# Constant matmuls on TensorE ahead of the level matmuls and of each wait for masked scores, in the three later parts of a hybrid decoder step

## The chip, the cores and the metric

The kernel runs on one core of one Trainium2 chip. The metric is the device time of the program in microseconds (us), the median of the runs. PE is TensorE, DVE is VectorE, ACT is ScalarE, POOL is GpSimd and SP is SyncE; PE's weight loads (PEld) are listed apart from its matmuls.

## What is computed

One decoder layer for 1,024 prompt tokens and 8 sample tokens, all in float32. A normalised input goes through one combined projection. From it come a windowed attention (16 query heads over 4 key heads) and a gated linear attention (GLA, 4 heads, a matrix state of 128 by 256 for each). Both are gated and added, projected and added to the input. Then comes PEER: for each token 8 heads choose 16 experts each out of 16,384, and the layer gathers for every (token, expert) pair one row of `peer_u` and one of `peer_v`, 1,024 numbers each:

```
def peer(h, ...):
    s = einsum(q, peer_subkeys);  eidx, g = top-16 over pairs, softmax
    act = gelu(einsum('thkd,td->thk', peer_u[eidx], x))
    return einsum('thk,thkd->td', g * act, peer_v[eidx])
```

The GLA part that matters here, for a chunk of tokens with decays b: the scores are q·k weighed with exp(b_t - b_s) below the diagonal, the output is scores @ v + (q exp(b)) @ S, and the state becomes exp(b_last) S + (k exp(b_last - b))ᵀ @ v.

## The kernel before, in words

The prompt is cut into four parts of two tiles of 128 tokens (`CH`, line 12). Each part passes projection, attention, GLA, gates, output projection, and routing. Part 0 does so alone. While parts 1, 2 and 3 (the three later parts) do so, all engines also work on the PEER rows of the tiles that are routed already: POOL gathers one row for each of 128 tokens at a time (512 KB) into a ring of 20 places and up to 6 spare ones (`pool_quad`, line 744, issue on L788), DVE multiplies the u rows with the tokens and sums (L1586), ACT makes the weights and diagonal matrices (L1298, L1307), and PE adds most v rows into PSUM as diag @ row, two matmuls of 512 columns a row (`pe_quad`, L972); DVE adds the other v rows (L1639). Line 774 makes POOL wait, before it gathers into a place, until the row that was there has been used. Two u rows and two v rows are a step (a quad). The last two tiles' PEER (from about 2,830 us on) has no layer work beside it.

The order is written out at build time: `stages` (line 209) gives each stage of a part a weight, `marks` (line 226) turns it into a quad number, and each engine's program calls `beside(stage)` to emit the quads that are due before that stage. `BY_PE` and `rows_by_pe` (lines 315 to 338) say how many v rows go to PE in a stage. Every engine runs its own list in order, so a wait of PE holds all quads that stand behind it.

A part's GLA consists of four units, one a head, each over two tiles j = 0, 1. For unit n:

- DVE (`factors`, line 2021) makes the decayed keys and queries; its last instruction, L2033, signals `k_ready`.
- PE (`recurrence`, line 1172) waits for `k_ready` (line 1176), and makes for each tile two banks of four level matmuls (L1185), then transposes keys (L1189). After the quads due at ("gla", n, 2) it takes a bank for each tile (line 1195), waits for the masked scores `sc_ready` (line 1196), multiplies them with v (L1197), adds query @ state (L1201, which for tile 1 needs the state that DVE updated with tile 0), and makes the state's increment (L1204). Then come the quads of ("gla", n, 4) and the unit "ga" of the combined projection (L1055), and the quads of the next unit.
- DVE (`recurrence`, line 2035) masks the level banks (L2042), sums them into the scores (L2045, signals `sc_ready`), gates (L2019), updates the state (L2054), and makes the differences for the next unit (L2002, L2003), with u and v rows between these.

PSUM: four banks are handed out in turn (`bank_turns`, line 437); `room` (line 600) waits until the bank's last user has emptied it. `cst` (line 488) is a constant tile of 538 columns; its first 128 are the identity `ident`.

Of the kernel before, what the change touches and what calls it, by code (L numbers as in the profile page):

```python
# [173 lines left out]
def pair_jobs(c):  # L174

    return [(t, min(2, CH[c] - t), P) for t in range(0, CH[c], 2)] + ([(ST, 1, NS)] if c == SC else [])


def gla_units(c):

    return [(h, t, n) for h in range(HB) for t, n, R in pair_jobs(c) if R == P]


def ga_after(c, n):

    h, t, k = gla_units(c)[n]
    return h if t + k == CH[c] else None
# [16 lines left out]
def together(c):  # L204

    return ("between", 0) == mixer_order(c)[-1]
# [240 lines left out]
def build(nc, a, o):  # L447
# [6 lines left out]
    with ctx:  # L454
        def sb(name, shape, dt=fp32):
            return ctx.enter_context(nc.sbuf_tensor(name, shape, dt))

        def sem(name):
            return ctx.enter_context(nc.semaphore(name))
# [28 lines left out]
        cst = sb("cst", [P, C_END])  # L488
# [34 lines left out]
        ident = cst[:, C_ID:C_ID + P]  # L523
# [20 lines left out]
        def recurrence_room(c):  # L544

            a0 = ringb if together(c) else arena
            gates0 = 5 * D if together(c) else 0
            Y = a0[:, gates0:gates0 + HB * CM].rearrange("p (h t) -> p h t", h=HB)
            Tt = a0[:, gates0 + HB * CM:gates0 + 2 * HB * CM].rearrange("p (h t) -> p h t", h=HB)
            E = a0[:, 0:8 * 256].rearrange("p (l t) -> p l t", l=8)  # L550
            Qd = a0[:, 8 * 256:16 * 256].rearrange("p (l t) -> p l t", l=8)
            E0 = [bTb[:, HB * CM + i * 256:HB * CM + (i + 1) * 256] for i in range(2)]
            M1 = (ringb[:, 8 * D:9 * D] if together(c) else Pbb[:, 0:D]).rearrange("p (l t) -> p l t", l=8)
            return Y, Tt, E, Qd, E0, M1
# [41 lines left out]
        def B(key):  # L596

            return bank[bank_of[key]]

        def room(pe, key):  # L600

            before = bank_before[key]
            if before is not None:
                pe.wait_ge(evac[owner[before]].sem, evac[owner[before]].at(before))
            return B(key)

        def emptied(eng, key):

            eng.wait_ge(evac[owner[key]].sem, evac[owner[key]].at(key))
# [40 lines left out]
        k_ready = Signal(sem("k_ready"), gk)  # L650
# [382 lines left out]
        def pe_program(pe):  # L1033
            mm, tr = nc.tensor.matmul, nc.tensor.transpose
# [12 lines left out]
            def token_major(c, kind, u, p):  # L1047
                p0, n, R = p
                w = wring[:, (c * NU + UNITS.index((kind, u))) % WR, :, :]
                key = (kind, c, u, p0)  # L1050
                ps = room(pe, key)
                for i in range(n):
                    lo = CH[c] * P if R == NS else (p0 + i) * P
                    for k in range(KC):
                        last = mm(ps[0:R, i * UC:(i + 1) * UC], nT[:, k, lo:lo + R], w[:, k, :], start=(k == 0), stop=(k == KC - 1))  # L1055
                last.then_inc(full.sem, full.did(key))

            def unit(c, kind, u):
                weights(c, kind, u)
                for p in pair_jobs(c):  # L1060
                    token_major(c, kind, u, p)

            def turn(key, t, R, g):
                ps = room(pe, key)
                for i in range(4):
                    k = 4 * g + i
                    last = tr(ps[:, i * R:(i + 1) * R], oa[0:R, t, k * P:(k + 1) * P], ident[0:R, 0:R])  # L1067
                last.then_inc(full.sem, full.did(key))

            pe.wait_ge(d_cst, 32)  # L1070
            for c in CC:
                CT, NQ = CH[c] * P, 4 * CH[c]
                wide = CT + (NS if c == SC else 0)
                _, _, E, Qd, E0, _ = recurrence_room(c)

                def beside(*point):
                    if c:
                        quads(MARKS[c][point])

                beside("norm", 0)  # L1080
                for t, R in tiles_of(c):
                    pe.wait_ge(n_tok.sem, n_tok.at((c, t)))
                    for g in range(2):
                        turn(("nT", c, t, g), t, R, g)
                for t, R in tiles_of(c):
                    emptied(pe, ("nT", c, t, 1))
                for b in range(FMB):
# [3 lines left out]
                    ps = room(pe, ("fm", c, b))  # L1091
# [80 lines left out]
                def recurrence(n):  # L1172
                    h, t0, nt = gla_units(c)[n]
                    emptied(pe, ("vb", c, h if together(c) else 3, pair_jobs(c)[-1][0]))
                    beside("gla", n, 0)
                    pe.wait_ge(k_ready.sem, k_ready.at((c, n)))
                    for j in range(nt):
                        col = slice(j * P, (j + 1) * P)
                        tok = slice((t0 + j) * P, (t0 + j + 1) * P)
                        for g in range(2):  # L1180
                            ps = room(pe, ("L", c, n, j, g))
                            for i in range(4):
                                l = 4 * g + i
                                kk, qq = (E[:, l, col], Qd[:, 1 + l, col]) if l < LV else (kbT[:, h, tok], qbT[:, h, tok])
                                last = mm(ps[:, i * P:(i + 1) * P], kk, qq, start=True, stop=True)  # L1185
                            last.then_inc(full.sem, full.did(("L", c, n, j, g)))
                    ps = room(pe, ("kdT", c, n))
                    for j in range(nt):
                        last = tr(ps[:, j * P:(j + 1) * P], E[:, 7, j * P:(j + 1) * P], ident)  # L1189
                    last.then_inc(full.sem, full.did(("kdT", c, n)))  # L1190
                    beside("gla", n, 2)
                    emptied(pe, ("kdT", c, n))
                    for j in range(nt):
                        v = vog[:, t0 + j, h * DV:(h + 1) * DV]
                        ps = room(pe, ("og", c, n, j))
                        pe.wait_ge(sc_ready.sem, sc_ready.at((c, n, j)))
                        mm(ps[:, 0:DV], scT[:, j, :], v, start=True, stop=False)  # L1197
                        if before:
                            emptied(pe, ("st", *before[-1]))
                        before.append((c, n, j))  # L1200
                        mm(ps[:, 0:DV], Qd[:, 0, j * P:(j + 1) * P], state[:, h, :], start=False, stop=True)\  # L1201
                            .then_inc(full.sem, full.did(("og", c, n, j)))
                        ps = room(pe, ("st", c, n, j))
                        mm(ps[:, 0:DV], kdTok[:, j, :], v, start=True, stop=True)\  # L1204
                            .then_inc(full.sem, full.did(("st", c, n, j)))
                    if ga_after(c, n) is not None and not together(c):
                        beside("gla", n, 4)
                        unit(c, "ga", ga_after(c, n))

                for what, n in mixer_order(c):  # L1210
                    if what == "at":
                        attention(n)
                    if what == "sat":
                        pe_sample_attention(pe, n)
                    if what == "between":
                        between()
                    if (what, n) == ("gate", 0):
                        gate_scores()
                    if what == "gla":
                        recurrence(n)  # L1220
                    if what == "ga":
                        unit(c, "ga", n)
# [8 lines left out]
                for t, R in tiles_of(c):  # L1231
                    for g in range(2):
                        turn(("uT", c, t, g), t, R, g)
# [7 lines left out]
                for t, R in tiles_of(c):  # L1241
                    pe.wait_ge(n2_ready.sem, n2_ready.at((c, t)))
                    for g in range(2):
                        turn(("n2T", c, t, g), t, R, g)
# [3 lines left out]
                for q in range(HC + 1):  # L1248
                    beside("q", q)
                    if q < HC:  # L1250
                        if q % 2 == 0:
                            w = weights(c, "wq", q // 2)
                        ps = room(pe, ("q", c, q))
# [3 lines left out]
                    if q >= 1:  # L1257
                        m = q - 1
                        emptied(pe, ("q", c, m))
                        ps = room(pe, ("s", c, m))  # L1260
# [3 lines left out]
                if c == SC:  # L1264
                    for g in range(4):
                        ps = room(pe, ("sR", g))
# [918 lines left out]
        @block.tensor  # L2185
        def _(pe):
            pe_program(pe)
# [66 lines left out]
```

## Time and profile before

| | us |
|---|---|
| median of 3 runs | 3485.74 |
| lowest, highest | 3481.46, 3486.98 |
| the profiled execution, its own time | 3483.83 |
| its span, first to last instruction | 3482.0 |
| PE, DVE, POOL busy | 2775.3, 2733.2, 1933.0 |
| mean granted clock of PE | 0.888 of full speed |

Busy time is a sum over stages with different limits, and a busy PE is not a PE at its peak. [...] A float32 matmul of the program appears in the rows as two MATMUL and two LDWEIGHTS records. GLA with its quads runs from 681 to 829 us in part 1, from 1,409 to 1,565 us in part 2 and from 2,297 to 2,455 us in part 3.

### The profile page before, as it was taken

How to read it: one execution, taken by the hardware profiler on the slowest of the kernel's cores; microseconds unless marked ns; L12 is line 12 of the kernel's file. 1: busy time of each engine (PE TensorE's matmuls, PEld its weight loads, DVE VectorE, ACT ScalarE, POOL GpSimd, SP SyncE). 2: the span in 40 equal slices, each digit the busy share in tenths (PEclk: the TensorE clock that was granted, in tenths of full speed). 3: DMA queues.
4: the chain of work that ended last, by engine and by line, in shares of the span. 5: the costliest groups of instructions: out<-in, count | busy, mean ns of one | idle time of the engine just before them, and what ended most of it. 6: DMA issues, size and time to landing. Idle time of an engine off the chain costs nothing.

```text
span 3482.0 us, 33342 instructions
## 1 busy us (share of the span) xinstructions
PE 2775.3 (80%) x9955; PEld 1759.1 (51%) x9955; DVE 2733.2 (78%) x5958; ACT 738.7 (21%) x1781; POOL 1933.0 (56%) x1820
## 2 busy tenths in 40 slices
PE   8889779888797989789999677978878756555555
PEld 7777767556663656454665354645656312111111
DVE  0641798997889868977889999889778878777776
ACT  1321123332211123323111112322210111101011
POOL 0000167777667757766666777777776744333332
PEclk9899889999899999899999898998989977777777
DMA  4224589999999999999999999999999999999997
GB/s 157 73 73 164 198 351 420 419 415 406 421 420 420 420 393 420 356 335 386 420 421 420 375 417 415 420 409 399 415 421 420 419 400 427 427 427 427 427 427 319
DMA packets 303219, 1297.19 MB, mean 373 GB/s; under 512 B 33352, under 2 KB 42592, under 8 KB 250016
## 3 DMA queue, kind: packets, MB, share of 16 engines
q0 software_dynamic: 260352, 1082.25, 76.3%
q1 hardware_dynamic: 42688, 212.81, 15.5%
q8 instruction: 81, 1.33, 0.1%
q14 instruction: 98, 0.80, 0.1%
HBM read 1279.34 MB, written 17.66 MB: 372 GB/s over the span
## 4 chain that ended last, share of the span: by engine, by line
DVE 29%; PE 27%; DMA 22%; POOL 9%; issue 8%; DVEq 3%; ACT 1%; ACTq 1%; PEldq 0%; PEld 0%; SPq 0%; POOLq 0%
PE banks L1055 9%; DVE ringb L1586 8%; DMA ringb<-in_uv,eidx 8%; PE vsum L972 8%; POOL ringb L788 7%; DVE acc L1639 5%; DMA ringb<-in_v,eidx 3%; DMA wring<-in_uv,eidx 3%; PE banks L1097 2%; DVE scT L2045 2%; PE n2p L1055 2%; PE banks L1255 2%; DMA qkb<-in_uv,eidx 1%; DMA wring<-in_w 1%; DMA arena<-in_uv,eidx 1%
## 5 line engine op out<-in xcount | busy, mean ns | idle before, releaser
L972 PE MATMUL vsum<-ringb,diag 128*128 128x512 f32 x1700 | 927.7, 685 | 305.1 <-ACT diag L1307 189.4
L788 POOL DMA_INDIRECT ringb<-in_u,eidx x655 | 710.5, 1085 | 737.2 <-DVE eidx L1720 431.0
L1586 DVE SCALAR_TENSOR_TENSOR ringb<-ringb,n2p 128x1024 f32<-128x1024 f32 x825 | 980.6, 1216 | 152.5 <-DMA ringb<-in_uv,eidx 97.0
L788 POOL DMA_INDIRECT ringb<-in_v,eidx x656 | 716.0, 1092 | 275.4 <-issue 179.1
L972 PEld LDWEIGHTS vsum<-ringb,diag 128*128 128x128 f32 x1700 | 342.0, 214 | 779.3 <-issue 425.9
L1055 PE MATMUL banks<-wring,nTb 128*128 128x256 f32 (+1 forms) x2768 | 626.3, 386 | 26.5 <-DMA wring<-in_w 23.8
L1055 PEld LDWEIGHTS banks<-wring,nTb 128*128 128x128 f32 (+1 forms) x2768 | 496.9, 181 | 159.3 <-DMA wring<-in_w 29.5
L1639 DVE SCALAR_TENSOR_TENSOR acc<-ringb,wgt,acc 128x1024 f32<-128x1024 f32 x316 | 405.0, 1282 | 18.9 <-DMA ringb<-in_v,eidx 15.7
L1307 ACT ACTIVATE diag<-cst,wgt 128x128 f32<-128x128 f32 x535 | 204.4, 397 | 856.7 <-DVE wgt L1602 604.6
L771 POOL DMA_INDIRECT ringb<-in_uv,eidx x170 | 159.9, 941 | 265.7 <-DVE banks L1639 126.6
L1097 PE MATMUL banks<-nTb,wring 128*128 128x256 f32 (+1 forms) x1056 | 239.1, 384 | 4.9 <-DMA wring<-in_w 2.8
L1097 PEld LDWEIGHTS banks<-nTb,wring 128*128 128x128 f32 x1056 | 202.1, 192 | 51.8 <-issue 17.9
L1255 PE MATMUL banks<-nTb,wring 128*128 128x256 f32 (+1 forms) x944 | 219.9, 387 | 1.9 <-ACT nTb L1329 1.9
L1255 PEld LDWEIGHTS banks<-nTb,wring 128*128 128x128 f32 x944 | 182.3, 194 | 49.6 <-issue 22.9
L1067 PE MATMUL banks<-cst,oab 128*128 128x128 f32 (+1 forms) x208 | 42.6, 388 | 92.5 <-DVE oab L1858 53.3
L1329 ACT ACTIVATE arena<-banks 128x512 f32<-128x512 f32 (+1 forms) x118 | 54.7, 488 | 285.9 <-PE banks L1255 245.9
L1639 DVE SCALAR_TENSOR_TENSOR banks<-ringb,wgt,banks 128x1024 f32<-128x1024 f32 x83 | 106.3, 1280 | 0.0
L1067 PEld LDWEIGHTS banks<-cst,oab 128*128 128x128 f32 (+1 forms) x208 | 38.3, 214 | 100.1 <-DVE oab L1858 46.0
L1350 ACT ACTIVATE Pbb<-banks 128x512 f32<-128x512 f32 (+1 forms) x56 | 30.7, 549 | 265.5 <-PE banks L1055 265.1
L1924 DVE CUSTOM_DVE_ANT_0 Pbb<-banks,cst,sink 128x256 f32<-128x256 f32 (+1 forms) x116 | 49.0, 470 | 41.8 <-PE banks L1113 41.3
L1329 ACT ACTIVATE vgb<-banks 128x256 f32<-128x256 f32 (+2 forms) x49 | 21.9, 447 | 268.1 <-PE banks L1055 143.1
L972 PE MATMUL vsum<-wring,diag 128*128 128x512 f32 x68 | 47.1, 830 | 36.1 <-ACT diag L1307 36.1
(421 smaller groups left out, 3579.3 us busy)
## 6 DMA issues: line engine op xcount, KB each, us to landing
wring<-in_w SPq DMA_DIRECT2D x152, 1024.0 KB, 7.7
ringb<-in_v,eidx POOLq DMA_INDIRECT x656, 15.4
ringb<-in_u,eidx POOLq DMA_INDIRECT x655, 13.5
n2t<-scratch_n SPq DMA_DIRECT2D x14, 512.0 KB, 6.5
bTb<-in_keysT SPq DMA_DIRECT2D x4, 1024.0 KB, 11.8
vgb<-in_xp SPq DMA_DIRECT2D x4, 1024.0 KB, 8.9
arena<-in_s SPq DMA_DIRECT2D x8, 512.0 KB, 7.4
out_ss<-arena SPq DMA_DIRECT2D x8, 512.0 KB, 12.8
```

The lines of the kernel that those rows point to most:

```text
L771: pool.indirect_dma_start(out=piece[s], out_offset=None, in_=a["uv"], in_offset=place).then_inc(piece_here[s], 16)
L788: pool.indirect_dma_start(out=ring[r], out_offset=None, in_=a["u"] if kind == "u" else a["v"], in_offset=place)\
L972: last = mm(out[:, g * 512:(g + 1) * 512], lhs, row[:, g * 512:(g + 1) * 512], start=(x == first), stop=(x == end))
L1055: last = mm(ps[0:R, i * UC:(i + 1) * UC], nT[:, k, lo:lo + R], w[:, k, :], start=(k == 0), stop=(k == KC - 1))
L1067: last = tr(ps[:, i * R:(i + 1) * R], oa[0:R, t, k * P:(k + 1) * P], ident[0:R, 0:R])
L1097: last = mm(ps[0:M, 0:wide], lhs, nT[:, k, 0:wide], start=(k == 0), stop=(k == KC - 1))
L1255: last = mm(ps[:, 0:wide], w[:, k, (q % 2) * P:(q % 2 + 1) * P], nT[:, k, 0:wide], start=(k == 0), stop=(k == KC - 1))
L1307: A(diag[:, n % DIAGS, :], ident, ACT.Copy, scale=wgt[:, m % 2, at:at + 1]).then_inc(diag_ready, 1)
L1329: A(dst, src, ACT.Copy, scale=scale).then_inc(evac["act"].sem, evac["act"].did(key))
L1586: STT(row, row, 1.0, n2, ALU.mult, ALU.mult, accum_out=dg[:, m % 2, at:at + 1]).then_inc(used(("u", x))[0], 1)
L1639: STT(made, row, wgt[:, m % 2, at:at + 1], taken, ALU.mult, ALU.add).then_inc(used(("v", x))[0], 1)
L2045: v.tensor_reduce(scT[:, j, :], M1.rearrange("p l t -> p t l"), axis=AX.X, op=ALU.add)\
```

## The change

A helper `warm(ps, n)` on PE issues n matmuls of the identity with the first 512 columns of the constant tile, into the bank `ps` that PE is about to use anyway. In parts 1, 2 and 3, six of them stand ahead of a unit's first level matmul, after the wait for the bank and ahead of the wait for `k_ready`, which moves behind them; and three stand ahead of each wait for masked scores. Every later matmul into the bank starts afresh (`start=True`), so that what they wrote is overwritten. Part 0 is as before.

```diff
+            def warm(ps, n):
+                for _ in range(n):
+                    mm(ps[:, 0:512], ident, cst[:, 0:512], start=True, stop=True)
...
                     beside("gla", n, 0)
-                    pe.wait_ge(k_ready.sem, k_ready.at((c, n)))
+                    if c == 0:
+                        pe.wait_ge(k_ready.sem, k_ready.at((c, n)))
                     for j in range(nt):
...
                         for g in range(2):
                             ps = room(pe, ("L", c, n, j, g))
+                            if c and j == 0 and g == 0:
+                                warm(ps, 6)
+                                pe.wait_ge(k_ready.sem, k_ready.at((c, n)))
                             for i in range(4):
...
                         ps = room(pe, ("og", c, n, j))
+                        if c:
+                            warm(ps, 3)
                         pe.wait_ge(sc_ready.sem, sc_ready.at((c, n, j)))
```

## Rows read from the trace of the kernel before

**Rows 1.** The page's 40 slices of the span: GB/s moved by DMA.

```profile
GB/s 157 73 73 164 198 351 420 419 415 406 421 420 420 420 393 420 356 335 386 420 421 420 375 417 415 420 409 399 415 421 420 419 400 427 427 427 427 427 427 319
```

**Rows 2.** Windows, the three GLA stretches: us, each engine busy, clock, DMA share, GB/s.

```profile
681.00:829.00 148.00, 127.27 (x453) 81.61 (x454) 130.12 (x205) 44.57 (x85) 115.44 (x102) 0.90 1.02 409
1409.00:1565.00 156.00, 129.74 (x492) 81.51 (x492) 127.22 (x204) 41.60 (x70) 106.72 (x93) 0.91 0.92 346
2297.00:2455.00 158.00, 129.45 (x461) 81.78 (x462) 138.22 (x216) 46.24 (x89) 123.84 (x113) 0.90 1.01 400
```

**Rows 3.** Timeline of POOL in part 1: start us, us, instruction, idle before it.

```profile
821.53 0.93 POOL L788 DMA_INDIRECT ringb<-in_v,eidx  x1 [0.30 <-issue]
822.77 0.94 POOL L788 DMA_INDIRECT ringb<-in_u,eidx  x1 [0.30 <-issue]
825.77 0.94 POOL L788 DMA_INDIRECT ringb<-in_u,eidx  x1 [2.07 <-PE vsum L972]
```

**Rows 4.** Waits of POOL, GLA of part 2, then of part 3: us, times, longest.

```profile
POOL ringb L788 <- PE vsum L972: 10.9, 5, 4.8
POOL n2t L788 <- PE vsum L972: 8.4, 1, 8.4
...
POOL ringb L788 <- issue: 29.3, 96, 0.3
```

**Rows 5.** DMA issues, median us to landing: in 600 to 680, then 2,420 to 2,460.

```profile
ringb<-in_u,eidx POOLq DMA_INDIRECT x22, 19.7
...
ringb<-in_u,eidx POOLq DMA_INDIRECT x14, 7.0
```

**Rows 6.** Timeline of PE, second unit of part 1: start us, us, instruction, idle before.

```profile
717.07 5.31 PE L972 MATMUL vsum<-ringb,diag 128*128 128x512 f32 x12
722.22 1.72 PE L1185 MATMUL banks<-arena 128*128 128x128 f32 x14
...
726.01 5.32 PE L972 MATMUL vsum<-ringb,diag 128*128 128x512 f32 x12
...
737.30 0.75 PE L1201 MATMUL banks<-state,arena 128*128 128x256 f32 x2 [3.89 <-DVE state L2054]
...
738.70 3.14 PE L972 MATMUL vsum<-oab,diag 128*128 128x512 f32 x4
```

**Rows 7.** Waits of PE in the GLA of part 1, 2 and 3: us, times, longest.

```profile
PE banks L1201 <- DVE state L2054: 13.4, 4, 3.9
PE banks L1185 <- DVE arena L2033: 3.8, 1, 3.8
PE banks L1197 <- DVE scT L2045: 3.3, 2, 1.9
...
PE banks L1201 <- DVE state L2054: 12.9, 4, 4.2
PE banks L1185 <- DVE arena L2033: 8.7, 1, 8.7
PE banks L1197 <- DVE scT L2045: 3.8, 2, 2.0
...
PE banks L1201 <- DVE state L2054: 14.5, 4, 6.2
PE banks L1185 <- DVE arena L2033: 8.2, 2, 6.7
PE banks L1197 <- DVE scT L2045: 5.1, 3, 2.0
```

**Rows 8.** Timeline of DVE, the same unit as rows 6.

```profile
723.31 0.69 DVE L2042 TENSOR_TENSOR Pbb<-banks,maskb 128x512 f32<-128x512 f32 x1 [1.85 <-PE banks L1185]
...
736.78 0.47 DVE L2054 SCALAR_TENSOR_TENSOR state<-state,bTb,banks 128x256 f32<-128x256 f32 x1
```

**Rows 9.** Windows, the 14 half-clock stretches within GLA: one, and their sum.

```profile
1413.65:1423.89 10.24, 6.22 (x29) 6.23 (x30) 10.08 (x11) 0.31 (x2) 8.41 (x7) 0.50 0.90 315
...
sum 88.75, PE 65.01 PEld 42.91 DVE 84.83 ACT 11.81 POOL 66.21; mean PE 4.64 PEld 3.07 DVE 6.06 ACT 0.84 POOL 4.73
```

## The prediction, made before the changed kernel ran

> **What bounds the kernel now.** I read the page's slices first: the DMA engines move about 420 GB/s in most slices from the seventh on (a slice is 87 us) [rows 1]. The reader should see that one ceiling, and so the gathers, set the pace over most of the span, and where the rate dips: in the 17th to 19th slice, 1,390 to 1,650 us, to 356 and 335. Second, windows over the three GLA stretches [rows 2], the only places where the change adds anything: 409, 346 and 400 GB/s, with PE busy 127 to 130 of 148 to 158 us, and DVE 127 to 138. So the edited stretches are those in which the gathers do not run at full rate.
>
> Third, who holds the gathers there. POOL starts one row each 1.24 us (822.77 less 821.53) [rows 3], which for 512 KB is 423 GB/s: at its best POOL just keeps the DMA engines filled, so a pause of POOL is not made good later. In part 1 it pauses at the end, 2.07 us, for a place that PE's v matmuls still hold [rows 3]. In part 2 it waits for PE six times, 19.3 us together; in part 3 only for its own issue, never for a place [rows 4]. A gather lands 19.7 us after issue in 600 to 680, where DMA has a queue, and 7.0 us after issue in part 3's GLA [rows 5]: little is queued there, and a pause of POOL soon empties the DMA engines. Thus PE paces part 2, is just level with the gathers at the end of part 1, and has some lead left in part 3.
>
> Fourth, PE itself. In part 1's second unit [rows 6] it comes from v matmuls straight into the level matmuls at 722.22, with no wait, and waits 3.89 us before L1201 for the state. Over the stretches [rows 7] its waits in the unit are 20.5, 25.4 and 27.8 us, 73.7 in all. Most are ahead of L1201 (40.8) and the scores (12.2); only 4 of the 12 units wait at all ahead of the levels, 20.7 us together (3.8, 8.7, and 8.2 in two pieces).
>
> **The change part by part.** It removes no work and no wait.
>
> *Price of a constant matmul.* The nearest row is the v matmul of the same 128x512 shape, float32: 12 records in 722.22 less 717.07, 5.15 us, so 0.43 a record and, with two records, 0.86 us a matmul at full clock [rows 6]. The next quad's twelve records last the same, 5.32 against 5.31; after the wait of 3.89 us four records last 3.14, so a matmul costs up to twice as much there, 1.72, which is the other end. I take 0.86, as the work before the constants is mostly without a pause. Six are 5.15 us, three 2.58. A unit gets 6 + 3 + 3 = 12, 10.3 us; a part 41.2; three parts 144 matmuls, 123.6 us.
>
> *What lies in waits.* The three ahead of tile 0's scores and the three ahead of tile 1's come before the wait for the state, which DVE ends: the mask starts at 723.31, and the state's update at 736.78, 13.5 us later [rows 8]. From the level start PE would need 3.8 (levels and keys, 722.22 to 726.01) + 5.15 (quads) + 2.58 + 1.3 (tile 0's three matmuls, of half the width) + 2.58 = 15.4 us to be at L1201 of tile 1, and the state was there after 15.1 (737.30). So DVE's chain, which starts from the levels, still just covers both triples, and the waits of rows 7 are used up by them. Each wait counts up to what stands in it: the 8.7 and 6.7 ahead of levels only for 5.15, the 6.2 ahead of L1201 only for 5.2. Covered: 20.5, 21.9 and 25.3, together 67.7 us. Not covered are nearly all sixes of units 2 to 4, where PE was late already.
>
> *Clock.* [...] With the waits filled I expect most, less 3.1 (half of the 6.22 busy us of the piece at 1,413.65, as 8.7 less 5.15 us of that wait stays open): 29.4.
> [...]
>
> *The wait for k_ready* is moved past the bank wait: the bank comes from a state or output product of the unit before or from the gate stage, more than a ga unit and its quads (over 10 us) earlier, so nothing. Behind PE's later arrival stand its own quads (v rows, which free POOL's places), and DVE, which waits for the level banks (1.85 us) [rows 8], with its dots and ACT's copies; these waits grow, and fall inside PE's delay. The 288 added MATMUL records bring 288 weight loads, counted in the 0.43, and no DMA but instruction fetch, 576 records in 33,342: nothing. SP's and POOL's queues get no instruction.
>
> *Sum on PE's path:* 123.6 - 67.7 - 29.4 = **26.5 us**. The ends, by the bounds: no clock back and the constants themselves at half clock where waits precede them, 56 and more; a clock return to the last piece, 23.
>
> *From PE to the end.* In part 2 POOL already waits for PE, and in part 1 it does so at the end, so the delay passes on in full. Part 3 has a lead that rows don't size: between nothing and all of its share (41.2 - 25.3 - 10.2 = 5.7). I take 3, the middle. Outside, gathers run at 420 from one stretch to the next [rows 1], so nothing is made good. 26.5 - 3 = 23.5. Against the profiled execution's 3483.8: 3507.3. The median stands 1.9 above it, so **3508**, after rounding down, for the median.
>
> **The rivals.**
>
> 1. *Forecast, 0.62:* as above, about +23.
> 2. *The gathers hide parts 1 and 3, 0.13.* For: POOL never waits in part 3 and only once in part 1. Against: that once is at the end, where the lead is gone. Only part 2 pays: 41.2 - 21.9 - 7.1 = 12.2 us, 3496 to 3498.
> 3. *The clock does not come back, 0.07.* [...] For: some wait stays ahead of L1201 in part 3. Against: all 14 pieces follow waits. 123.6 - 67.7 = 56, less 3: 3537, and more if constants run at half clock.
> 4. *Faster, 0.06.* Place: the four sixes of a part. If, with PE at full clock, it reached the levels before `k_ready` in all units, DVE would pace, the sixes would stand in waits, and the constants cost 123.6 - 61.8 - 55 = 7 us against 29 back: 22 us less on PE, of which only part 2 can pass it on, as POOL's rhythm floors the others; some 7 to 10 less, 3476. It decides from more than 5.15 us of wait ahead of levels in the later units; rows 7 have 1.5 (8.2 - 6.7) in one of nine and nothing in the others.
> 5. *Same, 0.12.* Leads in parts 1 and 3 swallow theirs and the part-2 piece gives its 3.1 back and DVE's covers more than I count: 5 us or less, 3486 to 3491.
>
> **How the numbers follow.** A measurement of this kernel tells 0.2%, 7 us, from no change. Slower by more: rivals 1, 2, 3, 0.82; same 0.12; faster 0.06. The time is the likeliest case's. The range takes in rival 2 and most of rival 5 below (3491), and above the forecast with half of the clock's return lacking (3508 + 15) and a few scores not covered (+7): 3530. Left out are rivals 3 and 4 and an edge of 5.
>
> **What would show it.** Right: in the windows of the three GLA stretches the granted clock near 1.0 instead of 0.90 or 0.91; the stretches longer by about 9, 12 and 6 us; PE's waits ahead of L1201 nearly gone, ahead of levels only in each part's first unit; DVE's waits for the level banks up several times; POOL waiting for PE's v matmuls in part 1 and a little in part 3, GB/s down to some 385, 320 and 385; stretches outside as long as before. Wrong: GLA stretches not longer (rival 4 or 5), clock still 0.9 (rival 3), or longer stretches with an unchanged end (rival 2).

## The result, and the profile after

The changed kernel took 3504.91 us, median of 5 runs (3498.41 to 3516.89), beside 3485.74 for the kernel before in the same comparison: ratio 1.006, interval 1.0035 to 1.0084, or 21 us slower (12 to 29; the two medians themselves are 19 us apart). The forecast was 3508, 23 slower. The profiled execution is the longest of the five, 3516.89 us with a span of 3515.1. How much of its 33 us over the kernel before is chance is worked out below with a second profiled execution. In the profile of after, lines stand lower: the levels are L1193, scores times v L1207, query @ state L1211, the mask L2052, the state's update L2064; the constants are L1065.

First the windows of the three GLA stretches, the columns of [rows 2]:

```profile
685.00:837.00 152.00, 151.62 (x542) 92.03 (x541) 127.97 (x203) 42.95 (x84) 113.80 (x100) 1.00 0.99 393
1413.00:1583.00 170.00, 165.06 (x603) 95.94 (x602) 130.28 (x214) 42.55 (x73) 108.68 (x95) 1.00 0.89 322
2322.00:2487.00 165.00, 159.68 (x555) 95.23 (x554) 137.96 (x218) 45.47 (x87) 123.66 (x114) 0.99 0.98 383
```

The reader is to see three things. The clock is full where it was 0.90 and 0.91. PE is busy in 152 of 152 us in part 1, and in 165 of 170 and 160 of 165 in the others, so hardly anything is left for a wait to swallow. And the gathers have slowed, 393, 322 and 383 GB/s for 409, 346 and 400. The page's slices show the same dips and the same ceiling elsewhere:

```profile
GB/s 156 72 77 170 184 360 420 419 407 387 421 420 419 420 402 417 341 312 353 420 405 420 379 412 417 420 407 398 385 421 420 419 392 419 427 427 427 427 427 333
```

PE's timeline in part 1's second unit, the columns of [rows 6]:

```profile
721.45 5.31 PE L1065 MATMUL banks<-cst 128*128 128x512 f32 x12
726.60 1.72 PE L1193 MATMUL banks<-arena 128*128 128x128 f32 x14
...
730.39 5.32 PE L972 MATMUL vsum<-ringb,diag 128*128 128x512 f32 x12
735.54 2.74 PE L1065 MATMUL banks<-cst 128*128 128x512 f32 x6
738.12 0.59 PE L1207 MATMUL banks<-vgb,scT 128*128 128x256 f32 x2
...
739.41 2.74 PE L1065 MATMUL banks<-cst 128*128 128x512 f32 x6
741.99 0.59 PE L1207 MATMUL banks<-vgb,scT 128*128 128x256 f32 x2
742.42 0.59 PE L1211 MATMUL banks<-state,arena 128*128 128x256 f32 x2
...
743.28 1.88 PE L972 MATMUL vsum<-oab,diag 128*128 128x512 f32 x4
```

Six constants are twelve records in 5.15 us (726.60 less 721.45), and here they delay the levels by all of it, since PE had come to them late and without a wait. The two threes take 2.58 each, and the 3.89 us ahead of query @ state in [rows 6] are gone. The four v records behind last 1.88 us where they lasted 3.14.

PE's waits in the GLA of parts 1, 2 and 3 (us, times, longest), to be held against [rows 7]:

```profile
PE banks L1211 <- DVE state L2064: 0.4, 1, 0.4
...
PE banks L1211 <- DVE state L2064: 2.8, 2, 1.6
PE banks L1193 <- DVE arena L2043: 1.9, 1, 1.9
PE banks L1197 <- DVE Pbb L2052: 0.2, 1, 0.2
...
PE banks L1211 <- DVE state L2064: 3.4, 2, 2.6
PE banks L1193 <- DVE arena L2043: 1.6, 1, 1.6
PE banks L1197 <- DVE Pbb L2052: 0.4, 1, 0.4
```

10.7 us are left of 73.7. The other side is POOL's waits for places, parts 1, 2 and 3 in turn, beside 2.07 us, 19.3 us and none in [rows 3, 4]:

```profile
POOL ringb L788 <- PE vsum L972: 5.2, 3, 3.2
POOL oab L788 <- PE vsum L972: 3.8, 2, 2.0
...
POOL ringb L788 <- PE vsum L972: 20.3, 8, 5.4
POOL n2t L788 <- PE vsum L972: 8.0, 1, 8.0
...
POOL ringb L788 <- PE vsum L972: 7.4, 2, 6.3
```

DVE's waits for the level banks (the mask's line), once for each part, where before they were 2.8, 12.0 and 2.6 us:

```profile
DVE Pbb L2052 <- PE banks L1193: 13.0, 6, 4.8
...
DVE Pbb L2052 <- PE banks L1193: 24.5, 6, 8.8
...
DVE Pbb L2052 <- PE banks L1193: 11.7, 6, 4.7
```

**Where the time is.** I took the start of the same instructions in both traces (PE's first matmul of a stage; for the start of a GLA, the DVE instruction that signals its first `k_ready`) and compared the lengths between them, in us, each less that of the kernel before. "Again" is a second profiled execution of the changed kernel, "before again" one of the kernel before.

| stretch | after | again | before again |
|---|---|---|---|
| start-up, to the first gathered row | +2.1 | -8.0 | +1.5 |
| from there to part 1's GLA | -0.4 | 0.0 | -0.1 |
| GLA of part 1 | +7.3 | +7.4 | -0.3 |
| behind it, to the start of part 2 | -3.7 | -3.6 | +0.1 |
| from there to part 2's GLA | +0.2 | +0.2 | -0.1 |
| GLA of part 2 | +10.3 | +10.3 | +2.5 |
| GLA of the sample tokens behind it | +10.4 | +6.4 | +9.8 |
| behind it, to part 3's GLA | -0.3 | -2.9 | -1.5 |
| GLA of part 3 | +7.9 | +7.9 | -0.6 |
| behind it, to the end | -0.8 | -0.9 | +0.4 |

The three GLA stretches repeat to within 0.1 us in the changed kernel: +25.6 and +25.5 together. Start-up and the sample tokens' GLA differ as much between two executions of one kernel as between the two kernels, so they are chance. That the profiled execution is 33 us longer, not 21, is their +12.5. One caution on part 2: its GLA is 2.5 us longer in the second execution of the kernel before too, and 2.6 and 2.5 us longer in experiments 9 and 10, which change nothing there. So of its +10.3 us, 7.8 to 10.3 belong to the constants.

### The profile page after: what moved, and what is told of

It is laid out like the page before. It is cut to its first block, busy times and chain, and to the rows that moved or that the text cites. A ratio compares the mean times of both kernels' runs of the same rounds, so it can differ in the third digit from the quotient of the medians.

```text
span 3515.1 us, 33894 instructions
## 1 busy us (share of the span) xinstructions
PE 2857.2 (81%) x10243; PEld 1795.1 (51%) x10243; DVE 2733.1 (78%) x5958; ACT 738.1 (21%) x1781; POOL 1936.7 (55%) x1820
## 4 chain that ended last, share of the span: by engine, by line
PE 31%; DVE 25%; DMA 22%; POOL 9%; issue 8%; DVEq 3%; ACT 1%; ACTq 0%; PEldq 0%; PEld 0%; SPq 0%; POOLq 0%
PE banks L1055 10%; PE vsum L972 8%; DMA ringb<-in_uv,eidx 8%; DVE ringb L1596 7%; POOL ringb L788 7%; DVE acc L1649 5%; DMA ringb<-in_v,eidx 4%; DMA wring<-in_uv,eidx 3%; PE banks L1065 2%; PE banks L1265 2%; PE n2p L1055 1%; DMA qkb<-in_uv,eidx 1%; DMA arena<-in_uv,eidx 1%; DMA wring<-in_w 1%; PE banks L1101 1%
## 5 line engine op out<-in xcount | busy, mean ns | idle before, releaser
L972 PE MATMUL vsum<-ringb,diag 128*128 128x512 f32 x1700 | 908.4, 673 | 314.7 <-ACT diag L1317 200.2
L1265 PEld LDWEIGHTS banks<-nTb,wring 128*128 128x128 f32 x944 | 183.5, 196 | 49.9 <-issue 22.4
L1065 PE MATMUL banks<-cst 128*128 128x512 f32 x288 | 129.5, 592 | 0.0
L1071 PE MATMUL banks<-cst,oab 128*128 128x128 f32 (+1 forms) x208 | 40.7, 374 | 98.4 <-DVE oab L1868 56.4
L1065 PEld LDWEIGHTS banks<-cst 128*128 128x128 f32 x288 | 54.7, 190 | 63.8 <-issue 63.1
## 6 DMA issues: line engine op xcount, KB each, us to landing
ringb<-in_v,eidx POOLq DMA_INDIRECT x656, 14.6
ringb<-in_u,eidx POOLq DMA_INDIRECT x655, 13.4
bTb<-in_keysT SPq DMA_DIRECT2D x4, 1024.0 KB, 11.2
```

Source lines behind the costliest of these rows:

```text
L972: last = mm(out[:, g * 512:(g + 1) * 512], lhs, row[:, g * 512:(g + 1) * 512], start=(x == first), stop=(x == end))
L1065: mm(ps[:, 0:512], ident, cst[:, 0:512], start=True, stop=True)
L1265: last = mm(ps[:, 0:wide], w[:, k, (q % 2) * P:(q % 2 + 1) * P], nT[:, k, 0:wide], start=(k == 0), stop=(k == KC - 1))
```

## The experiments

Each comparison has its own runs of the kernel before, whose medians were 3484 to 3487 us. The diffs are against the changed kernel.

**1. The change once more.** No edit.

> The changed kernel once more, for a second profile. Theory A (constants not covered by waits delay PE, PE paces the gathers at the end of each GLA stretch): 3500 to 3512 us, part 1 to 3 longer by about 7, 11 and 8 us as in the first profile. The first profile also shows 10 us more in the sample GLA behind part 2, where nothing was added. If that belongs to the change it comes again; if it is the chance of one execution, the sample GLA takes its 80 us as before and the profiled span is about 3504.

3507.93 us over 6 runs, ratio 1.006 (1.0043 to 1.0077), span 3498.8 in the profiled execution. The slowdown repeats, and so do the lengths of the edited stretches, above.

**2. The sixes alone.**

```diff
                         ps = room(pe, ("og", c, n, j))
-                        if c:
-                            warm(ps, 3)
```

> Only the six constant matmuls ahead of the levels stay. Theory A: 61.8 us added, 15.6 of it in waits, about 5 us back from the clock, so 41 on PE and some 38 at the end: 3524 us, slower than the change itself, because the threes pay for themselves. Rival (gathers hide parts 1 and 3): a third of that, about 3498. Rival (threes and sixes cost alike): half of the change, 3495.

3525.17 us, ratio 1.0109 (1.0091 to 1.0126). The windows of part 1, 2 and 3:

```profile
685.00:840.00 155.00, 137.63 (x484) 84.85 (x483) 124.58 (x199) 41.63 (x78) 106.97 (x98) 0.92 0.97 375
1410.00:1585.00 175.00, 153.27 (x522) 89.93 (x521) 134.31 (x226) 45.84 (x77) 107.52 (x96) 0.91 0.85 309
2320.00:2490.00 170.00, 144.91 (x482) 85.45 (x483) 144.19 (x240) 44.61 (x76) 122.86 (x113) 0.92 0.96 372
```

Half of the constants are gone and the kernel is slower than with all. The sixes move the whole unit back, and the waits for scores and state still stand behind them (3.5 and 13.8 us in part 1) with the clock at 0.91 or 0.92. The GLA of part 1 is 14.6 us longer than before, twice the change's 7.3.

**3. The threes alone.**

```diff
                             if c and j == 0 and g == 0:
-                                warm(ps, 6)
                                 pe.wait_ge(k_ready.sem, k_ready.at((c, n)))
```

> Only the threes ahead of the masked scores stay. Theory A: 61.8 us added, 52 of it in waits ended by DVE, 24 back from the clock: PE 15 us ahead, of which only part 2 can pass on its third or less, since POOL's rhythm is the floor elsewhere: 3479 to 3484 us. If the clock's return is worth nothing: 10 us slower, 3495. If the waits do not cover them: 3520 and more.

3479.29 us, ratio 0.9982 (0.9971 to 0.9992), so faster by 0.2% (0.1 to 0.3). The same windows:

```profile
680.00:824.00 144.00, 138.22 (x505) 87.53 (x506) 130.30 (x207) 45.24 (x87) 113.81 (x100) 0.98 1.02 406
1405.00:1560.00 155.00, 144.43 (x552) 87.78 (x551) 130.65 (x217) 42.39 (x73) 110.05 (x96) 0.98 0.95 357
2290.00:2442.00 152.00, 139.72 (x508) 87.07 (x507) 138.21 (x220) 45.85 (x85) 119.50 (x107) 0.98 1.00 392
```

The threes alone bring the clock to 0.98, and the stretches are 4.8, 5.1 and 6.0 us shorter than before. With experiment 2 this places the loss: it is the sixes, and the threes pay for themselves.

**4. Twice as many.**

```diff
-                                warm(ps, 6)
+                                warm(ps, 12)
...
-                            warm(ps, 3)
+                            warm(ps, 6)
```

> Twelve and six instead of six and three. Theory A: next to nothing of the second 123.6 us is covered (some 7) and no clock is left to win, so about 115 us above the change: 3620 us. If PE were not the pace in parts 1 and 3: a third, 3545.

3617.93 us, ratio 1.0384 (1.0364 to 1.0404). Window of part 1, and POOL's waits for PE in it:

```profile
683.00:873.00 190.00, 189.75 (x631) 108.80 (x629) 125.42 (x200) 43.86 (x84) 112.33 (x98) 1.00 0.82 308
```

```profile
POOL oab L788 <- PE vsum L972: 27.4, 4, 7.3
...
POOL ringb L788 <- PE vsum L972: 23.6, 6, 7.0
```

The GLA of part 1 is 48.0 us longer than before, 40.7 more than in the changed kernel, for 48 constants more: 0.85 us each. With no wait and no clock left to give, a constant costs its whole price. The chain from there is open to see: PE busy in 189.75 of 190 us, POOL 51 us without a place, the gathers at 308 GB/s.

**5. The kernel before, profiled once more.** One execution.

> The kernel before, for a second profile. The sample GLA (from part 2's last ga unit to its first rb unit) took 79.4 us in the first, and 82 to 90 in five profiles of changed kernels that add nothing there. If that is chance, this profile shows more than 79.4, up to 85; if the changed kernels lengthen it, 79 to 80. The three GLA stretches as in the first profile to within 1 us.

3495.58 us, span 3493.7. The sample tokens' GLA took 89.3 us, more than the 85 expected at most, and part 2's GLA was 2.5 us longer, where at most 1 us was expected. Windows of the sample tokens' GLA, of this execution and then of the one shown ahead of the prediction:

```profile
1558.00:1647.00 89.00, 76.90 (x207) 30.54 (x205) 54.19 (x96) 21.58 (x50) 44.74 (x45) 0.87 0.94 338
```

```profile
1555.00:1634.00 79.00, 73.36 (x205) 28.94 (x203) 54.41 (x98) 21.80 (x50) 43.66 (x43) 0.94 0.99 375
```

The same code and work, 10 us apart. ACT's waits for the sample tokens' loads are 50.5 us here, 39.8 in the other and 49.7 in the changed kernel. Of 14 profiled executions in this study the one with 79.4 us is the shortest; the others are 2.7 to 10.4 us longer. So this term is taken out of all readings. The executions were not all on the same chip; four on one chip, whose code is the same there, are still 4 us apart.

**6. Part 2 alone.**

```diff
-                                warm(ps, 6)
+                                if c == 2:
+                                    warm(ps, 6)
...
-                        if c:
+                        if c == 2:
                             warm(ps, 3)
```

> Constants in part 2 alone. Theory A (PE paces part 2, its delay passes on whole): part 2 longer by 10.5 us, parts 1 and 3 unchanged, the end 8 to 12 later: 3493 to 3497 us. If the hand-over from PE to the gathers were partly hidden in part 2: less than 5.

3488.55 us, ratio 1.002 (1.0009 to 1.0031), 7 us. That is less than the 8 to 12 us, and the 3493 to 3497, that were expected. The GLA of part 2 is 10.3 us longer than before, as in the whole change, and 7.8 longer than in experiment 5's execution; both lie within the interval (3 to 11 us).

**7. Constants only where [rows 7] have a wait:** six in each part's first unit, four ahead of tile 1's scores, none ahead of tile 0's.

```diff
                             if c and j == 0 and g == 0:
-                                warm(ps, 6)
+                                if n == 0:
+                                    warm(ps, 6)
...
-                        if c:
-                            warm(ps, 3)
+                        if c and j == 1:
+                            warm(ps, 4)
```

> Constants only where PE waits anyway: six ahead of the levels in a part's first unit, four ahead of tile 1's scores, none ahead of tile 0's. Theory A: 18 x 0.86 + 48 x 0.86 = 57 us added, about 53 of it in waits, 27 back from the clock: PE 20 us and more ahead over three parts, granted clock 0.98 or above in all three stretches; part 2 passes on 5 to 8, the leads of parts 1 and 3 are given back behind them as with the threes alone: 3474 to 3480 us. If PE is only faster where matmuls precede the wait for tile 0 too: as the threes alone.

3476.06 us, ratio 0.9986 (0.9972 to 0.9999), the lowest median of the study, not told apart from experiment 3. The windows, and PE's waits in part 1:

```profile
682.00:823.00 141.00, 133.08 (x495) 82.28 (x493) 129.18 (x205) 43.63 (x84) 111.42 (x98) 1.00 1.02 406
1412.00:1558.00 146.00, 137.52 (x532) 82.68 (x531) 122.64 (x193) 38.65 (x67) 103.17 (x91) 0.99 0.95 356
2294.00:2446.00 152.00, 137.69 (x498) 83.85 (x497) 136.85 (x216) 43.69 (x86) 119.68 (x107) 0.98 1.01 400
```

```profile
PE banks L1212 <- DVE state L2065: 6.3, 4, 2.5
PE banks L1194 <- DVE arena L2044: 1.6, 1, 1.6
```

Nearly the clock of the whole change, for 66 constants instead of 144, and part of the waits for the state is still open. The three stretches are 6.1, 5.7 and 3.3 us shorter than before, 15 together, where 20 and more were expected.

**8. Constants of 128 columns.**

```diff
-                    mm(ps[:, 0:512], ident, cst[:, 0:512], start=True, stop=True)
+                    mm(ps[:, 0:P], ident, cst[:, 0:P], start=True, stop=True)
```

> As the change, but each constant matmul has 128 columns instead of 512: the count stays, the time falls to a quarter, 31 us in all. Theory A (what counts is time not covered, and filled waits hold the clock): about 12 us uncovered, waits mostly open, so at most a third of the clock comes back (10 us): 3484 to 3492 us, clock 0.92 or below in the stretches. If the number of matmuls or of weight loads were the price: 3500 and more. If a few short matmuls hold the clock: below 3480.

3487.44 us, ratio 1.0006 (0.9995 to 1.0018): no difference that this can tell. The clock is 0.95, 0.91 and 0.91, where 0.92 or less was expected in all three. The same number of matmuls at a quarter of the width costs little (their 288 records keep PE busy for 38.2 us, the wide ones for 129.5), and gives part of the clock back in part 1 alone. They also leave the waits open: PE waits 13.0, 11.2 and 13.9 us for the state, nearly the 13.4, 12.9 and 14.5 of [rows 7]. So this run does not tell whether the width or the open waits keep the clock down.

**9 and 10. Part 1 alone, part 3 alone** (as 6, with `c == 1` and `c == 3`).

> Constants in part 1 alone. Theory A: part 1's GLA longer by 7 us as in the change, of which up to 3 comes back in the second half of part 1: the end 3 to 7 later, 3487 to 3491 us. Rival (the gathers' lead hides part 1): within 1 us of before, 3484 to 3485, with POOL's wait for PE at the end of the stretch as short as before (2 us).

> Constants in part 3 alone. Theory A: part 3's GLA longer by 7.9 us and the end later by about as much less a lead of 3: 3488 to 3492 us. Rival (the lead hides all of it): the stretch 7.9 longer and the end where it was, 3484 to 3485.

Part 1: 3492.47 us, ratio 1.0014 (1.0002 to 1.0026), 5 us; its GLA is 7.4 us longer, and 3.7 of that are given back before part 2. Part 3: 3492.05, ratio 1.0009 (0.9999 to 1.002), which alone is inconclusive; in the trace its GLA is 8.1 us longer, and from the GLA's start to the end of the program 6.8. So part 1 reaches the end by its runs, and part 3 by the trace.

**11 and 12. Experiment 7, and DVE takes more of part 2's v rows:** 26 and 22 of them on PE instead of 31.

```diff
-                    rate[q] = BY_PE[last[0]]
+                    rate[q] = 1.2 if c == SC and last[0] == "gla" else BY_PE[last[0]]
```

(1.0 instead of 1.2 in the second.)

> The covered kernel, with 26 instead of 31 v rows on PE in part 2's GLA (a share of 1.2 instead of 1.45 a quad), the other five on DVE. Theory A, PE paces part 2: 5 x 1.72 = 8.6 us less on PE, 6.4 more on DVE, which has 23 us free there: part 2 shorter by 4 to 7 us, 3469 to 3473 us. If DVE's chain from levels to state paces it by now: no change or up to 4 slower.

> The same with 22 v rows on PE. Theory A: PE no longer paces, DVE with 11.5 us more is level with POOL's rhythm: like the share of 1.2 or up to 3 us slower, 3469 to 3476 us.

Both forecasts missed: 3483.96 us, ratio 0.9995 (0.9983 to 1.0007), and 3484.85, 0.9989 (0.9976 to 1.0001). From its first level matmul, part 2's GLA is 132.2 and 131.2 us long, beside 131.3 in experiment 7. PE's waits there, of experiment 11:

```profile
PE banks L1212 <- DVE state L2065: 8.4, 4, 2.9
```

In experiment 7 this line is 3.4 us. The rows taken from PE came back as waits for the state, and DVE's own waits for the level banks fell from 8.9 to 1.2 us. So DVE's chain from the levels to the state paces part 2 once PE is relieved, and it had been given the rows.

## Why the prediction was right or wrong, point by point

**Right in kind, and shown by runs.**

- *Price, 0.86 us.* 0.43 a record in the unit shown, 0.85 a matmul by experiment 4.
- *Clock, 29.4 us back.* The term is 32.5 less 3.1, and the 32.5, which also gives the lower end of 23, is half of the 65.0 us that PE was busy at granted clock 0.50 [rows 9]. It was my estimate, and no run shows it by itself. The traces show this in its place. In the kernel before, one v record of 128x512 starts 0.85 us after the other at granted clock 0.50 and 0.43 after it at 1.00 (medians, worked out from the trace). And PE's busy time over the three windows is 476.4 us, 89.9 more than the 386.5 of [rows 2], for 123.6 us of constants: about 34 us came back, a little over 32.5, as the windows are not cut at the same instruction. Rival 3 is out: the clock came back whole, to 0.99 or 1.00, and experiments 2 (0.91 and 0.92) and 8 (0.91 to 0.95) show what a partly returned one looks like.
- *What lies in waits, 67.7 us.* 73.7 less 10.7 is 63.0. With 34 back this makes 123.6 - 63.0 - 34 = 26.6, against stretches that are 25.6 and 25.5 us longer.
- *Which constants cost.* "Not covered are nearly all sixes of units 2 to 4": experiments 2, 3 and 7 say the same from three sides.
- *The way to the end.* POOL's waits for PE appeared in part 1 and in part 3, and the rates came to 393, 322 and 383 where some 385, 320 and 385 were said. Rival 2 is out by experiment 9 for part 1 and, by the trace of experiment 10 and both executions of the changed kernel, for part 3. Rival 5 is out by the interval, 12 to 29 us.
- *Rival 4's condition* (PE at the levels before `k_ready` in all units) did not come about: after the change only two of the twelve units wait there. Its price was sound: where the sixes are dropped the winner is faster, by 0.1 to 0.2%, no more, since "POOL's rhythm floors the others". That floor is shown below.

**Mis-sized.** The parts were to lengthen by 8.6, 12.2 and 5.7 us, and it was 7.3, 10.3 and 7.9. The sum, 26.5, was off by 1; the parts were off by 1.3, 1.9 and 2.2, and that these cancelled is luck. In part 3 I had counted 25.3 of 27.8 us as covered; 5.4 stayed open, so 22.4 were.

**Misplaced: the lead.** The step that failed is "the delay passes on in full" for part 1, with a lead of 3 us for part 3. It was the other way round. Part 1's 7.3 us lost 3.6 or 3.7 before part 2. Part 3's 7.9 us lost 0.8 or 0.9 on the way to the end, and even that need not be a lead: the same tail is 3.0 us shorter in experiment 6, which delays nothing in part 3. That the two errors nearly cancel, 3.7 lost where nothing was foreseen and 0.9 where 3 was, is luck too, and the close total of 3508 rests on it. "Stretches outside as long as before" failed behind part 1. The prediction had read "gathers run at 420 from one stretch to the next" from [rows 1], but these show 393 in the 15th slice and 386 and 375 in the 19th and 23rd, so the gathers were not at their ceiling all the way.

The starts of POOL's gathers, by their number, less those of the kernel before (us; worked out from the traces, one row a gather):

```
gather   before    after   covered   threes   sixes   doubled   narrow
1         406.3     +2.1     +0.9     -0.6    -0.6     -3.8      -2.7
241                 +1.5     +2.1     +0.6    +3.3    +21.8      -2.6
277       829.5     +9.0     +0.6     -1.0   +13.5    +44.1      -2.4
321                 +8.1     -4.8     -6.7   +12.8    +44.1      -3.0
381                 +8.3     -0.2     -1.3   +12.7    +44.1      -2.8
481                 +8.8     +1.7     +0.1   +12.7    +44.2      -2.7
521                 +5.7     +1.4     -1.1    +9.4    +41.1      -5.3
641                 +5.6     -1.8     -1.2    +9.3    +41.0      -5.4
```

Up to gather 481 the delay stays nearly whole. Between 481 and 521, at the start of part 2 (1,148 to 1,209 us before), the three delayed kernels make up 3.1 to 3.3 us, whether they were 9 or 44 us late. But the kernel with 128-column constants, which is not late against its own start, makes up 2.6 us there as well. So this is no lead that swallows a delay. What the traces show of it: POOL waits for nothing of PE's between these gathers, in any of the kernels of this table. It waits for places that DVE's products of u rows still hold, 5.8 us before, 1.6 after, 2.9 with the 128-column constants. Why DVE frees them earlier I have not separated; it stays open.

A gain is mostly given back too: at gather 321 the kernel with the threes alone is 6.7 us ahead, at 381 only 1.3, while DMA runs at 420 GB/s in both kernels. Against their own first gathers, the threes alone have 0.6 us left at gather 641 and experiment 7 has 2.7, of the 4.8 and 6.1 us that they win in part 1's GLA. The threes' 6.0 us from part 3's GLA are gone at the end as well, where experiment 7 keeps its 3.3.

**The clock.** All fourteen half-clock pieces of [rows 9] began in a wait of PE (ten of them) or within 1 us behind one (four), and these waits were 2.0 to 8.7 us long. Closing those waits, not merely adding work, gave the clock back: 72 constants ahead of the levels left it at 0.91 to 0.92, and 72 ahead of the scores brought it to 0.98. A mean granted clock of 0.888 over 3,482 us is some 780 us at half clock, as the trace of the kernel before has no other values than 0.50 and 1.00, and PE was busy in 539 us of them (worked out from that trace). Half of that, some 270 us of PE's time, would go at full clock. This is an estimate from the 0.85 and 0.43 us a record, and much of it stands where the gathers set the pace. The 34 us returned in three stretches are 1.0% of 3484. What speaks against this change is its price: of 123.6 us of work only 63 fell into waits, and 34 came back.

## What to carry to other kernels

Price filler matmuls against the wait that holds them, wait by wait. Here one takes 0.86 us. Those ahead of the scores, mostly inside waits, left the stretches 4.8 to 6.0 us shorter (experiment 3); those outside any wait cost 0.85 us each (experiment 4). The return was 34 us, beside 32.5 for half of the busy time at half clock. Put them where the trace shows a wait and nowhere else; 66 of them gave nearly the clock of 144 (0.98 to 1.00, beside 0.99 and 1.00). Then ask whether a stage made shorter hands anything on: gathers at 420 GB/s took back most of what part 1 won, and DVE's chain stopped part 2.

## What the runs showed of the hardware that I had not expected

- Executions whose code is the same in a place differ by up to 10 us in two places: the time of the first gathered row (398.3 to 408.4 us) and the sample tokens' GLA (79.4 to 89.8 us), in which ACT waits for loads beside the gathers (39.8 and 50.5 us in the two executions of the kernel before). They were not all on the same chip, and how much belongs to the chip stays open. The runs of the kernel before spread from 3473 to 3497 us, so of effects near 5 us the stretch in the trace says more than the median.
- 128-column constants, as many as the 512-column ones, left the clock at 0.95, 0.91 and 0.91, hardly over the 0.90 and 0.91 of the kernel before, while the wide ones gave 0.99 to 1.00. The short ones also left most of PE's waits open, so the two causes are not separated.
- Two sets of 72 constants did opposite things: ahead of the levels they made the kernel 1.1% slower at a clock of 0.91 to 0.92, ahead of the scores 0.2% faster at 0.98.
